# Convolved feed-forward on one Trainium2 core: more pairs in seven products, older taps on ScalarE, scaled input on GpSimd

## What was changed

Pairs 2 and 4 join the chained ones, so that only pair 0 is direct, and the scaled input is read from pair 4 on. ScalarE makes the two older taps of both blocks, four more instructions for each pair, into a buffer `taps`; VectorE adds them to the centre tap for both blocks in one instruction for each tap. GpSimd makes the scaled input and its sums, which VectorE made before.

```diff
-        SCALED_FROM = 6
-        CHAINED = (1, 3, 5) + tuple(range(SCALED_FROM, F2))
+        SCALED_FROM = 4
+        CHAINED = tuple(range(1, F2))
...
+        taps = hq.rearrange("p (b x s) t -> p b x s t", b=2, x=2)
...
-                    if m == 3:
+                    if m == 2:
                         pe.wait_ge(rooted, 10 + i)
...
             if scaled and only == SCALED_FROM:
-                pe.wait_ge(x_summed, y.sums0 + 3)
+                pool2.wait(pe, name + "_sums")
...
                 f(cu[:, s % 4, :], uu[:, s % 4, :], ACT.Identity, scale=cols[:, wc + s:wc + s + 1],
                   bias=cols[:, bc + s:bc + s + 1]).then_inc(ffc, 1)
+            for back, tap in ((1, 1), (2, 0)):
+                for s in (2 * m, 2 * m + 1):
+                    w = wc + (tap - 2) * 2 * F2 + s
+                    f(taps[:, m % 2, tap, s % 2, back:width], uu[:, s % 4, 0:width - back], ACT.Copy,
+                      scale=cols[:, w:w + 1]).then_inc(ffc, 1)
             if m + 1 in CHAINED:
                 keep_partial_sum(act, name + "_up", m + 1, 2)
...
+        def scaled_input(pool, link, g, name, i):
+            width = L - tokens(name).start
+            pool.wait_ge(rooted, 10 + i)
+            pool.wait_ge(res_scaled, 8 * i + 8)
+            for j in range(4):
+                last = g.tensor_tensor(hf_scaled[name][:, 2 * j:2 * j + 2, :], hf[:, 2 * j:2 * j + 2, tokens(name)],
+                                       over(rs[:, 0:width], 2), ALU.mult)
+            link(last)
+            pool2.reach(x_sums(link, g.tensor_tensor, name + "_up", scaled=True, count=False), name + "_up_sums")
...
-                if m == 2:
-                    for j in range(4):
-                        last = tt(hf_scaled[name][:, 2 * j:2 * j + 2, :], hf[:, 2 * j:2 * j + 2, tokens(name)],
-                                  over(rs[:, 0:width], 2), ALU.mult)
-                    link(last)
-                if m == 4:
-                    x_sums(link, tt, up, scaled=True)
...
-                for s in (2 * m, 2 * m + 1):
-                    dve.wait_ge(ffc, layer * 2 * F2 + s + 1)
-                    for back, tap in ((1, 1), (2, 0)):
-                        at = wc + tap * 2 * F2 + s
-                        c = cu[:, s % 4, back:width]
-                        ins = stt(out=c, in0=uu[:, s % 4, 0:width - back], scalar=cols[:, at:at + 1], in1=c, op0=ALU.mult,
-                                  op1=ALU.add)
-                        if back == 1:
-                            link(ins)
-                        else:
-                            ins.then_inc(conv_done, 1)
+                for back, tap, made in ((1, 1, 4), (2, 0, 6)):
+                    dve.wait_ge(ffc, 6 * (layer * F2 + m) + made)
+                    c = cu[:, (2 * m) % 4:(2 * m) % 4 + 2, back:width]
+                    ins = tt(c, c, taps[:, m % 2, tap, :, back:width], ALU.add)
+                    if back == 1:
+                        link(ins)
+                    else:
+                        ins.then_inc(conv_done, 2)
...
+            scaled_input(pool, link, g, "ffa", 0)
+            scaled_input(pool, link, g, "ffb", 2)
```

More of the change, by code:

```diff
@@ L392, in program @@
                               ("rw_o", Seven(FIRST["rw_o"], T2, [4], (0, 4), SPLIT, 1, 4, GB, True), 1),
-                              ("ffa_up", Seven(FIRST["ffa_up"], T2, [4], (0, 4), CHAIN, 1, F2, GB, True, CHAINED), 2),
+                              ("ffa_up", Seven(FIRST["ffa_up"], T2, [4], (0, 4), CHAIN, 1, F2, GB, True, CHAINED), 1),
                               ("ffa_down", Seven(FIRST["ffa_down"], T2, [4, 4, 3], (4, 0), SPLIT, 0, 4, 0, True), 6),
@@ L397, in program @@
                               ("sb_o", Seven(FIRST["sb_o"], L2 // 2, [4], (0, 4), SPLIT, 1, 4, GB, True), 1),
-                              ("ffb_up", Seven(FIRST["ffb_up"], L2 // 2, [4], (0, 4), CHAIN, 1, F2, GB, True, CHAINED, len(CHAINED)), 2),
+                              ("ffb_up", Seven(FIRST["ffb_up"], L2 // 2, [4], (0, 4), CHAIN, 1, F2, GB, True, CHAINED, len(CHAINED)), 1),
                               ("ffb_down", Seven(FIRST["ffb_down"], L2 // 2, [4, 4, 3], (4, 0), SPLIT, 0, 4, 0, True), 6)):
@@ L602, in program @@
         dve2 = Marks(sem("time_mix_dve"), "wa_summed rk kk_floor kkn")
-        pool2 = Marks(sem("time_mix_pool"), "heads_scaled wa_scaled g2_filled")
+        pool2 = Marks(sem("time_mix_pool"), "heads_scaled wa_scaled g2_filled ffa_up_sums ffb_up_sums")
         y1_sq, hn_raw = sem("y1_squared"), sem("hn_raw")
@@ L993, in x_sums @@
             last = tt(t4, b21, t2, ALU.subtract)
-            if count:
-                last.then_inc(x_summed, 1)
+            return last.then_inc(x_summed, 1) if count else last
         def seven_vector(dve, tt, name, quads, then=None, ready=1):
@@ L1872, in ffn_vector @@
             uu, cu, act2 = uu_of[name], cu_of[name], act2_of[name]
-            wc = COLS["conv_w"] + layer * 3 * 2 * F2
             dve.sem_inc(ffm, 2)
```

## The program it belongs to

```python
def conv_glu_ffn(x, w_up, conv_w, conv_b, w_down):
    u = x @ w_up
    c = u.shape[-1]
    u = lax.conv_general_dilated(
        u, conv_w.reshape(CONV_WIDTH, 1, c).astype(u.dtype),
        window_strides=(1,), padding=[(CONV_WIDTH - 1, 0)],
        dimension_numbers=('NWC', 'WIO', 'NWC'), feature_group_count=c) + conv_b
    gate, val = jnp.split(u, 2, axis=-1)
    return (jax.nn.silu(gate) * val) @ w_down
...
        h = h + conv_glu_ffn(rms_norm(h, norm_ffn_g[layer]), ffn_up[layer], ffn_conv_w[layer],
                             ffn_conv_b[layer], ffn_down[layer])
```

## Baseline

| | |
|---|---|
| median of three runs | 1359.53 us |
| the profiled execution's own time | 1359.75 us |
| its span in the trace | 1357.9 us |
| TensorE matmul busy | 1332.1 us, 98% of the span |
| VectorE busy | 963.3 us, 71% |
| ScalarE busy | 350.1 us, 26% |
| GpSimd busy | 27.8 us, 2% |
| granted TensorE clock | 0.999 |
| 820 to 860 us (up projection, first layer) | TensorE 40.00, VectorE 38.82, ScalarE 15.91 us busy |
| 1200 to 1240 us (up projection, second layer) | TensorE 40.00, VectorE 38.71, ScalarE 15.81 us busy |

### Profiler output for the unedited kernel

The page is one execution under the profiler, slowest core; times in us unless marked ns, Lnnn a source line. Parts: engine busy times, 40 slices in busy tenths (PEclk is TensorE's granted clock), DMA queues, the critical chain, the costliest instruction groups (busy, mean ns, idle before and its releaser), DMA issues.

```text
span 1357.9 us, 29952 instructions
## 1 busy us (share of the span) xinstructions
PE 1332.1 (98%) x12482; PEld 1253.4 (92%) x12482; DVE 963.3 (71%) x1965; ACT 350.1 (26%) x812; POOL 27.8 (2%) x34
## 2 busy tenths in 40 slices
PE   9999999999999999999898999999999999999997
PEld 7999889999999997888887999999999779999997
DVE  4897467447885557768655799996685566999965
ACT  2261202251000032242332233341111432333311
POOL 0040000000002000000000000000000000000000
PEclk9999999999999999999999999999999999999999
DMA  9444244246444431331000444444544114444551
GB/s 370 177 151 161 109 149 177 75 161 235 160 175 167 166 146 71 116 129 59 4 4 9 155 156 156 157 171 171 186 156 156 63 49 143 160 177 157 183 182 72
DMA packets 57136, 190.76 MB, mean 140 GB/s; under 512 B 9232, under 2 KB 11536, under 8 KB 56752
## 3 DMA queue, kind: packets, MB, share of 16 engines
q1 hardware_dynamic: 50768, 180.93, 36.7%
q10 hardware_dynamic: 6240, 7.97, 1.8%
HBM read 187.82 MB, written 1.05 MB: 139 GB/s over the span
## 4 chain that ended last, share of the span: by engine, by line
PE 88%; DVE 8%; ACT 3%; issue 1%; DMA 1%; DVEq 0%; ACTq 0%; PEldq 0%
PE ps L2143 70%; PE ps L929 16%; PE ps L1029 2%; DVE arena L1900 1%; DMA arena<-in_x_t 1%; DVE arena L982 1%; DVE arena L980 0%; ACT arena L1507 0%; DVE arena L985 0%; DVE arena L1888 0%; DVE arena L1703 0%; ACT arena L2496 0%; DVE arena L983 0%; DVE arena L991 0%; DVE arena L990 0%
## 5 line engine op out<-in xcount | busy, mean ns | idle before, releaser
L2143 PE MATMUL ps<-arena,ring 128*128 128x128 f32 (+6 forms) x3584 | 570.0, 308 | 3.6 <-DMA ring<-in_stream 1.3
L2143 PEld LDWEIGHTS ps<-arena,ring 128*128 128x128 f32 x3584 | 501.7, 191 | 42.8 <-issue 5.5
L2143 PE MATMUL ps<-arena 128*128 128x128 f32 (+13 forms) x5102 | 494.0, 264 | 7.0 <-ACT arena L1507 2.4
L2143 PEld LDWEIGHTS ps<-arena 128*128 128x128 f32 (+5 forms) x5102 | 450.1, 170 | 25.7 <-issue 9.5
L980 DVE TENSOR_TENSOR arena<-ring 128x512 f32<-128x512 f32 x132 | 91.4, 693 | 95.9 <-PE ps L2143 95.4
L929 PE MATMUL ps<-arena 128*128 128x136 f32 (+1 forms) x1216 | 151.0, 277 | 0.0
L954 ACT COPY arena<-ps 128x128 f32<-128x128 f32 (+2 forms) x104 | 27.7, 267 | 466.9 <-PE ps L2143 405.9
L929 PEld LDWEIGHTS ps<-arena 128*128 128x128 f32 x1216 | 144.3, 190 | 0.1
L929 PE MATMUL ps<-arena,ring 128*128 128x136 f32 (+1 forms) x912 | 116.4, 277 | 1.0 <-DVE arena L993 1.0
L929 PEld LDWEIGHTS ps<-arena,ring 128*128 128x128 f32 x912 | 110.0, 190 | 1.8 <-DVE arena L993 1.4
L982 DVE TENSOR_TENSOR arena<-arena,ring 128x512 f32<-128x512 f32 x132 | 92.9, 703 | 4.6
(11 more groups left out here) (290 smaller groups left out, 968.3 us busy)
## 6 DMA issues: line engine op xcount, KB each, us to landing
ring<-in_stream SPq DMA_DIRECT2D x342, 512.0 KB, 3.9
consts<-in_consts ACTq DMA_DIRECT2D x1, 1420.0 KB, 12.1
arena<-in_mem_t ACTq DMA_DIRECT2D x1, 1024.0 KB, 7.4
res<-in_x_t ACTq DMA_DIRECT2D x1, 1024.0 KB, 17.1
out_t<-arena SPq DMA_DIRECT2D x4, 256.0 KB, 2.5
arena<-in_x_t ACTq DMA_DIRECT2D x3, 256.0 KB, 6.1
arena<-in_g ACTq DMA_DIRECT2D x1, 640.0 KB, 6.0
arena<-in_w ACTq DMA_DIRECT2D x2, 256.0 KB, 4.7
```

Of the source, the lines that this page charges most:

```text
L2143: return nc.tensor.matmul(out, lhs, rhs, start=start, stop=stop)
```

## Forecast, written ahead of the run

The prediction took TensorE to set the time in block two's up projections, with ScalarE's order deciding. It summed 1359.5 - 3.4 (pairs 2 and 4) + 26 (waits for the kept copy) + 2 (rough start) to about 1384 us, between 1373 and 1395.

## On the chip

The edit cost 2.7% of the run time.

The changed kernel takes 1396.51 us (median of four runs, 1395.93 to 1397.8) against 1359.49 us beside it: a ratio of 1.0274, 95% interval 1.0261 to 1.0286, 37.0 us slower. The profiled execution's span is 1394.0 us.

What follows compares the result with a forecast made beforehand.

Steps and rivals of the forecast that it cites:

- main term: Up projections of block two: four tap copies ahead of the kept copy delay product 7 by 0.62 us a pair, 26 us in all.
- slack of 1.02 us: ScalarE between centre taps and product 7's start: 0.56 us idle plus 0.46 us from the copy's end to product 7.
- The spacing of 0.41 us for a tap: ScalarE: a copy of 272 columns with a column as its scale holds it 0.41 us, so four cost 1.64 us.
- The step that failed: Pairs 2 and 4 of both layers: seven products take 6.49 us against 7.33 direct, taking 4 x 0.84 = 3.4 us off.
- VectorE isn't the limit: VectorE in block two: it saves work but waits for taps and Silu; not the limit, so nothing counted for its saving.
- a rough start: First pairs of each layer: about 2 us added for both layers together.

## Afterwards

### Why the prediction had the side and the cause, but too small a size

The forecast was 1384 us, between 1373 and 1395; the kernel took 1396.5.

**The main cause.** ScalarE works in program order, and the change put four tap copies of pair m (1.64 us) ahead of the short copy that keeps a partial sum of pair m+1, which TensorE needs before product 7. TensorE waited in every one of the 42 pairs: a pair went from 6.49 to 7.21 us in the first layer, from 6.25 to 7.01 in the second. Moving that one copy ahead of the taps, with nothing else altered, took the kernel from 1396.5 to 1366.9 us: 29.6 of the 37.0 us. In the traces 22.8 us of this lie in pairs 6 to 21 and 6.2 us in the first six pairs of the layers, 1.7 us of these a stretch at a lower granted clock (0.57 in the mean over 4 us) that followed one long wait for the copy.

**The prediction's main term was right in kind, a little small.** It set the taps' 1.64 us against a slack of 1.02 us and counted 0.62 us a pair, 26 us in all. The trace shows 0.72 us: the start is 0.65 us late, and product 7 itself takes 0.07 us longer to get going. That 0.62 came so close to 0.65 is partly luck. It left out the 0.15 us from the end of the copy to product 7, and it counted 0.12 us too much, since the first tap starts 0.10 us ahead of the centre taps' end and the copy lasts 0.25 us, not 0.27. The spacing of 0.41 us for a tap, read from another scaled copy before the layer, held exactly. The Trainium skill, page "ScalarE: Activation LUTs", section "What ACT_TABLE_LOAD costs", gives an activation with one pointer operand as 186 + 93 + 0.833 ns an element and an overlap of 93 ns back to back; for 271 elements that is an estimate of 505 ns long and 412 ns apart, and the trace agrees with 508 ns in the mean for the taps of 271 elements and 0.41 us from one to the next.

**The step that failed: pairs 2 and 4 in seven products would take 3.4 us off.** The price came from TensorE alone, 7.33 us for a direct pair against 6.49 in seven products, and that holds where weight sums are ready in time. In the first pairs of a layer VectorE isn't ready. With the kept copy ahead of the taps, making these pairs direct again (and reading the scaled input from pair 6 on) brought 3.9 us, from 1366.9 to 1363.0: there the seven products cost time. With them in seven products, pairs 2 and 3 of the first layer took 8.9 and 7.7 us, and TensorE stood about 1 us in each until VectorE had their weight sums. In the changed kernel itself, with the copy behind the taps, this was not tried.

**The same error from the other side: that VectorE isn't the limit, and that 2 us cover a rough start.** The first holds in the settled pairs, where VectorE's busy share fell from 38.8 to 30.7 us in 40. It does not hold at the start: there VectorE multiplies each pair's result by the norm's factor besides, has weight sums for every pair, and is slowed by GpSimd, so the 2 us set aside for a rough start were too few. The forecast comes to 4.8 us for the first six pairs of both layers together (ten pairs at 0.62, less 3.4, plus 2), and the trace shows 13.6 us there (6.6 and 7.0). That is 8.8 of the 12.4 us by which the forecast was too low; the settled pairs, 23.3 against 19.8 us, make most of the rest. With GpSimd's work alone put into the kernel before, the time rose by 1.9 us. Giving the scaled input back to VectorE was no cure: the changed kernel gained 1.5 us by it, and with the kept copy ahead of the taps the kernel lost 9.5 us, 4.3 of them at a lower granted clock behind two long waits for VectorE.

**The sum.** Forecast: +26 for the order, -3.4 for the pairs, +2 for the start, 24.6 us. Measured: 29.6 for the order and 3.9 for the pairs, each by undoing it; of the 3.6 us left, 1.9 are GpSimd's, measured alone in the kernel before. The last 1.7 us go with the older taps on ScalarE: the kernel with these, and with the copy ahead of them, took 1363.0 us, and the one that differs in the taps alone 1361.4. That is hardly more than the scatter of these runs, so the taps on ScalarE brought nothing, and what they cost is known only roughly.

### What to carry to other kernels

A low busy share on an engine says nothing about where new work may stand in its order: before adding work, find the copies that another engine waits for, measure the gap ahead of each, and put the new work behind them. A price per tile read in the settled part of a loop holds there; for the first passes ask which engine feeds them and whether it keeps up. Handing work to an idle engine is free only if it doesn't slow the engine it was meant to relieve.

### What the runs showed of the hardware that was not expected

GpSimd slows VectorE strongly. While GpSimd ran eight instructions of 544 columns, nearly all of VectorE's two-input instructions on SBUF took 1.71 to 1.85 us in place of 0.69 to 0.72; two sums, four weight sums and two tap adds took 13.7 us in all where such instructions take 5.7, so 8.0 us of VectorE's time were lost in the first layer to save it instructions of about 5.5 us. GpSimd's own four sums took 1.67 to 1.81 us each; in the kernel with GpSimd's work alone one that ran while VectorE stood idle took 1.33 us. VectorE's instructions with one input in PSUM and one in SBUF kept their 0.43 us, and TensorE and ScalarE showed no change. The Trainium skill, page "SBUF — State Buffer", section "SBUF: two separate sides", says that GpSimd and a VectorE instruction with two SBUF inputs exclude each other for a whole instruction; the trace agrees in that each engine's instructions start about 1.75 us apart, VectorE's and GpSimd's in turn. A turn is 0.3 us shorter than the two alone (0.72 and 1.33 us), so not all of an instruction's traced length is exclusive.

The granted clock fell behind some long waits of TensorE. The view by stretches of the changed kernel in the second layer (clock third from the end):

```profile
1172.00:1177.00 5.00, 5.00 (x47) 5.00 (x47) 4.25 (x6) 1.25 (x5) 2.20 (x2) 1.00 0.59 210
1177.00:1180.00 3.00, 0.69 (x7) 0.50 (x5) 2.96 (x6) 2.75 (x7) 0.00 (x0) 1.00 0.00 0
1180.00:1184.00 4.00, 3.75 (x19) 3.79 (x20) 3.24 (x9) 0.79 (x3) 0.00 (x0) 0.57 0.15 33
1184.00:1188.00 4.00, 4.00 (x38) 4.00 (x37) 3.35 (x6) 2.52 (x7) 0.00 (x0) 1.00 0.71 234
```

TensorE had waited 2.55 us; then the granted clock was 0.57 in the mean over 4 us, most of them at the lower of the two levels, 1.2 GHz, and product 7 took 1.87 us in place of 0.97 and the 16 instructions behind it 2.54 in place of 1.78, so 1.7 us were lost. A wait of 2.60 us in the first layer was not followed by this. With the scaled input made by VectorE, the kept copy still behind the taps, a wait of 2.46 us was followed by it and one of 2.56 us was not. With the kept copy ahead of the taps as well, waits of 2.75 and 2.72 us both were; in the first layer the view reads:

```profile
815.00:819.00 4.00, 3.28 (x14) 3.28 (x15) 3.24 (x8) 0.59 (x2) 0.00 (x0) 0.58 0.54 206
```
